# Cutting the 576 tokens of every weight product into 256 and 320 columns instead of 288 and 288

## The chip, the cores and the metric

The kernel runs on one core of a Trainium2 chip. The metric is the device time of one execution in microseconds. TensorE (PE) multiplies, and loads its stationary operand by separate weight loads (PEld in the profile); VectorE (DVE) and ScalarE (ACT) do elementwise work and are the only ones that read PSUM here; GpSimd (POOL) does small elementwise work in SBUF and issues some DMAs; SyncE (SP) issues the rest.

## What is computed

One layer of a streaming encoder for two groups of requests that share the weights: 512 tokens of a prompt (`TP`) and 64 of a sample (`TS`), so `T` = 576 tokens of width 1024. Cut to what matters:

```
def trunk(x, c, ...):                       # for the prompt and for the sample
    hn = rmsnorm(x, norm1_g) * (1 + sc1) + sh1
    proj = hn @ w_in                        # 1024 x 9232
    ya = (pb * causal_dwconv(pc * ph)) @ w_a_out
    q, k, v = silu(causal_dwconv(qkv))      # width 4
    o, s = gated_delta_rule(q, k, v, g, beta, s0)   # chunks of 64 tokens, 8 heads
    yb = (rmsnorm(o) * silu(z)) @ w_b_out
    x = x + gt1 * ((sigmoid(ga) * ya + sigmoid(gb) * yb) @ w_o)
    hn = rmsnorm(x, norm2_g) * (1 + sc2) + sh2
    x = x + gt2 * (relu(hn @ w_ff1) ** 2 @ w_ff2)   # 4096 wide
    return rmsnorm(x, final_g) * (1 + scf) + shf
```

All tensors are float32. The modulations sc, sh and gt come from small products of silu(c) with ada_w.

## The kernel before, in words

**Layout.** Activations lie feature-major: 128 features on the partitions, the 576 tokens along the row, prompt first (columns 0 to 511), sample behind it (512 to 575). A weight product computes one tile of 128 output features for all tokens; there are 160 of them (`N_ALL`), numbered n = 0 to 159: 24 for q, k and v, 32 mixed with the delta rule, 16 behind it, 8 each for `w_a_out`, `w_b_out` and `w_o`, and 64 for the two feed-forward layers.

**Split precision.** Each float32 operand is cut into a high and a low part of type fp32r, and a product is the sum of three: w_hi\*a_hi, w_hi\*a_lo, w_lo\*a_hi. A weight tile is 8 blocks (`KT`) of 128x128. Functions `products` and `two_products` therefore issue, for each block k and each of the three pairs, two matmuls: h = 0 writes tokens 0 to 287 to PSUM bank 2b of `gp`, h = 1 writes tokens 288 to 575 to bank 2b+1, both from column 0 of the bank (`HALF` = 288). That is 8 x 3 x 2 = 48 matmuls for a product, each with a weight load of its own, and 7680 in all. `gp` has four banks; b = n % 2 says which two a product uses. `two_products` (two places: products 0 and 1, and 96 and 97) runs two products side by side while their operand is still being made, at the first place with the small gate products `gate_rows` (L637, 64 columns of weights) between.

**Evacuation.** ACT waits for `tile_done`, copies the two banks to SBUF and so counts up `bank_free`; product n+2 waits for that count, and for `w_lo_done`. Two forms: `qkv_in` (24 products) writes into the padded row `xp` of a convolution, with a gap of three columns between prompt and sample, by three ACTIVATEs (0 to 287, 288 to 511, 512 to 575: L1003 to L1005). `evac` (136 products, L1047) writes all 576 tokens by one ACTIVATE, whose access pattern is 2 runs of 288 on both sides (`bank`, `halves`). After either, `w_split` (L912) makes w_hi of the weights two products on, and DVE's `lo_split` (L1234) makes w_lo.

**Order.** It is written out by hand in each engine's program. SP loads weight tiles four ahead (`w_raw`). The products of the delta rule (turn, step_p, step_x and so on, in `dp`) are put between the parts of weight products in `mixed`; products of ada_w are put between others in `ada_late`. Streams of weight products in hardware loops (`pe.Fori`) stand alone: q, k, v (products 4 to 19), `w_a_out`, and the feed-forward layers.

```
for wp, ap in ((w_hi, hi), (w_hi, lo), (w_lo, hi)):
    for h in range(2):
        last = T_.matmul(gp[:, 2 * b + h, 0:HALF], wp[:, b, k, :],
                         ap[:, k, h * HALF:(h + 1) * HALF], ...)
```

Of the kernel before, what the change touches and what calls it, by code (L numbers as in the profile page):

```python
# [27 lines left out]
ACT = mybir.ActivationFunctionType  # L28
# [4 lines left out]
TP, TS = 512, 64  # L33
T = TP + TS
HALF = T // 2
CH = 64
NCH = T // CH
H = 8
# [62 lines left out]
def build(nc, t_in, t_out):  # L101
# [3 lines left out]
    def sb(name, shape, dt=F32, at=None):  # L105
        size = 4
        for s in shape[1:]:
            size *= s
        size = -(-size // 32) * 32
        if at is None:  # L110
            at = cur[0]
            cur[0] += size
        return nc.alloc_sbuf_tensor_at(name, shape, dt, offset=at)
# [30 lines left out]
    ones = sb("ones", [P, P])  # L144
    id64 = sb("id64", [P, CH])
    neg = sb("neg", [P, CH])
    lvl = sb("lvl", [P, LEVELS, CH])
    vecs = sb("vecs", [P, NVEC])
# [11 lines left out]
    xp = sb("xp", [P, 2, 584], at=r_xp)  # L160
# [4 lines left out]
    x_tok = sb("x_tok", [P, 5, D], at=r_ds)  # L165
    ab_raw = sb("ab_raw", [P, KT, CH], at=r_ds + 20480)
    ab_hi = sb("ab_hi", [P, KT, CH], F32R, at=r_ds + 22528)
    ab_lo = sb("ab_lo", [P, KT, CH], F32R, at=r_ds + 24576)
# [34 lines left out]
    gp = nc.alloc_psum_tensor("gp", [P, 4, 512], F32)  # L203
# [10 lines left out]
    S = {}  # L214
# [322 lines left out]
    def _(pe):  # L537
        T_ = nc.tensor

        def products(n, b, hi, lo, ready=None, start=0, k0=0, k1=KT):  # L540

            if k0 == 0:
                pe.wait_ge(S["w_lo_done"], n + 1)
                pe.wait_ge(S["bank_free"], n + 1)
            for k in range(k0, k1):
                if ready:
                    pe.wait_ge(S[ready], start + k + 1)
                for wp, ap in ((w_hi, hi), (w_hi, lo), (w_lo, hi)):
                    for h in range(2):
                        last = T_.matmul(gp[:, 2 * b + h, 0:HALF], wp[:, b, k, :],  # L550
                                         ap[:, k, h * HALF:(h + 1) * HALF],
                                         start=(k == 0 and wp is w_hi and ap is hi),
                                         stop=(k == KT - 1 and wp is w_lo))
            if k1 == KT:
                last.then_inc(S["tile_done"], 1)

        def two_products(n, hi, lo, ready, start, also=None):

            lag = 4
            for step in range(KT + lag):  # L560
                if step < KT:
                    pe.wait_ge(S[ready], start + step + 1)
                    if also:
                        also(step)
                for b, k in ((0, step), (1, step - lag)):
                    if not 0 <= k < KT:
                        continue
                    if k == 0:
                        pe.wait_ge(S["w_lo_done"], n + b + 1)
                        pe.wait_ge(S["bank_free"], n + b + 1)  # L570
                    for wp, ap in ((w_hi, hi), (w_hi, lo), (w_lo, hi)):
                        for h in range(2):
                            last = T_.matmul(gp[:, 2 * b + h, 0:HALF], wp[:, b, k, :],  # L573
                                             ap[:, k, h * HALF:(h + 1) * HALF],
                                             start=(k == 0 and wp is w_hi and ap is hi),
                                             stop=(k == KT - 1 and wp is w_lo))
                    if k == KT - 1:
                        last.then_inc(S["tile_done"], 1)
# [13 lines left out]
        for g in range(3):  # L592
            n = min(P, NVEC - g * P)
            last = T_.transpose(B0[:, g * P:g * P + n], vrows[0:n, g, :], ident[0:n, 0:n])
# [5 lines left out]
        def sums(f, name, a, b, n=0):  # L600
            pe.wait_ge(S[name], n + f + 1)
            for h, bank in enumerate((a, b)):
                last = T_.matmul(bank[:, 0:HALF], ones[:, :], acc[:, f % 2, h * HALF:(h + 1) * HALF],  # L603
                                 start=(f == 0), stop=(f == KT - 1))
            last.then_inc(S["ss_all"], 1)

        for f in range(KT):
            b = f % 2
# [25 lines left out]
        def gate_rows(k):  # L634
            for wp, ap in ((ab_hi, a_hi), (ab_hi, a_lo), (ab_lo, a_hi)):
                for h, bank in enumerate((B1, B2)):
                    last = T_.matmul(bank[0:CH, 0:HALF], wp[:, k, :], ap[:, k, h * HALF:(h + 1) * HALF],  # L637
                                     start=(k == 0 and wp is ab_hi and ap is a_hi),
                                     stop=(k == KT - 1 and wp is ab_lo))
            if k == KT - 1:  # L640
                last.then_inc(S["ab_ready"], 1)

        two_products(0, a_hi, a_lo, "h_ready", 0, gate_rows)
        for n in (2, 3):
            products(n, n % 2, a_hi, a_lo)
        with pe.Fori(1, NQKV // 4 - 1) as i:
            for j in range(4):
                products(4 * i + j, j % 2, a_hi, a_lo)
# [8 lines left out]
        for n in range(NQKV - 4, NQKV):  # L657
            products(n, n % 2, a_hi, a_lo)
            if n == NQKV - 4:
                squares(0)  # L660

                pe.wait_ge(S["ab_rows"], 1)
                pe.wait_ge(S["row_a"], 3)
                pe.wait_ge(S["pool_ready"], 1)
                for c in range(NCH):
                    for p in range(2):
                        sel = ident[:, :].rearrange("p (q r) -> p q r", q=4)[:, 0:3, p:H:2]
                        last = T_.matmul(B2[64 * p:64 * p + 64, 12 * c:12 * c + 12], rows[:, c * CH:(c + 1) * CH], sel,
                                         start=True, stop=True)
                last.then_inc(S["tok_t"], 1)  # L670
# [196 lines left out]
        for n in range(N_WO, N_WO + KT):  # L867
            products(n, n % 2, a_hi, a_lo, "y_split", 0)
            if n == N_WO + 1:
                ada_columns(B3, mrow_l, 6)  # L870
        total(0)
        two_products(N_FF, a_hi, a_lo, "h_ready", KT)
        ada_late(3, 0)
        ada_late(3, 1)
# [17 lines left out]
        for t in range(5):  # L892
# [5 lines left out]
            for f in range(KT):  # L898
                last = T_.transpose(gp[0:rows_n, 2 * (t % 2) + f // 4, (f % 4) * P:(f % 4 + 1) * P],
                                    y_fm[:, f, t * P:t * P + rows_n], ident[:, :])  # L900
# [4 lines left out]
    def _(act):  # L905
        AC = nc.scalar.activation
        ch = Chain(act, S["act_own"])

        def w_split(n, group, j):

            act.wait_ge(raw_full[j], 16 * (group + 1))
            AC(w_hi[:, j % 2, :, :], w_raw[:, j, :, :], ACT.Copy).then_inc(S["w_hi_done"], 1)  # L912

        def bank(b):
            return gp[:, 2 * b:2 * b + 2, 0:HALF]

        def halves(t):
            return t.rearrange("p (h c) -> p h c", h=2)


        act.wait_ge(S["vecs_done"], 1)
        for g, name in enumerate(("c_p", "c_s")):
            a0 = VEC[name][0]
            last = AC(c_act[:, :, g], vecs[:, a0:a0 + KT], ACT.Silu)
        last.then_inc(S["c_act"], 1)
        for f in range(KT):
            b = f % 2
# [70 lines left out]
        def qkv_in(n, group, j):  # L998

            b = j % 2  # L1000
            act.wait_ge(S["tile_done"], n + 1)
            act.wait_ge(S["tails_done"], n + 1)
            AC(xp[:, b, 3:3 + HALF], gp[:, 2 * b, 0:HALF], ACT.Copy)  # L1003
            AC(xp[:, b, 3 + HALF:3 + TP], gp[:, 2 * b + 1, 0:TP - HALF], ACT.Copy)
            AC(xp[:, b, 6 + TP:6 + T], gp[:, 2 * b + 1, TP - HALF:HALF], ACT.Copy).then_inc(S["bank_free"], 1)  # L1005
            w_split(n + 2, group + (j + 2) // 4, (j + 2) % 4)

        def qkv_out(n, b):
# [4 lines left out]
        for n in range(4):  # L1013
            qkv_in(n, 0, n)
            if n:
                qkv_out(n - 1, (n - 1) % 2)
            gates(n)
# [8 lines left out]
        with act.Fori(1, NQKV // 4 - 1) as i:  # L1026
            for j in range(4):
                qkv_in(4 * i + j, i, j)
                qkv_out(4 * i + j - 1, (j - 1) % 2)
        for j in range(4):  # L1030
            n = NQKV - 4 + j
            qkv_in(n, n // 4, j)
            qkv_out(n - 1, (j - 1) % 2)
            if j == 1:
                ln_exp()
                chunk_norms(0)
# [6 lines left out]
        def evac(n, b, out, func=ACT.Copy, scale=1.0, also=None, value=0):  # L1043
            act.wait_ge(S["tile_done"], n + 1)
            if also:
                act.wait_ge(S[also], value)
            AC(halves(out), bank(b), func, scale=scale).then_inc(S["bank_free"], 1)  # L1047

        def chunk_decay(c):
            act.wait_ge(S["dd_done"], c + 1)  # L1050
# [47 lines left out]
        for j, steps in enumerate(((1, 2), (3, 4), (5,), ())):  # L1098
            n, t = N_TAIL + j, j // 2
# [41 lines left out]
        with act.Fori(0, 2) as i:  # L1141
            for j in range(4):
                n, b = N_WA + 4 * i + j, j % 2
# [5 lines left out]
        with act.Fori(0, 2) as i:  # L1149
            for j in range(4):  # L1150
                n, b = N_WB + 4 * i + j, j % 2
# [14 lines left out]
        for t in range(KT):  # L1166
            n, b = N_WO + t, t % 2
# [27 lines left out]
        for t in range(KT):  # L1195
            n, b = N_ALL - KT + t, t % 2
# [458 lines left out]
```

## Time and profile before

| | |
|---|---|
| median of 3 runs | 1343.66 us (1343.45 to 1346.63) |
| the profiled execution: its time | 1341.15 us |
| the profiled execution: its span, first to last instruction | 1339.4 us |
| granted TensorE clock, mean | 0.986 of full |
| busy: PE, weight loads | 1292.5 us (96%), 1204.7 us (90%) |
| busy: DVE, ACT, POOL | 605.5 us (45%), 467.7 us (35%), 126.6 us (9%) |
| share of the chain that ended last, by engine | PE 92%, ACT 3%, DVE 3%, issue 1% |
| share of that chain, by line | L550 (matmuls of `products`) 74% |
| DMA | 136.78 MB, mean 102 GB/s |

Durations of matmuls in the profile contain their latency, so that neighbours overlap; how fast matmuls follow each other is read from their starts, or from the length of a stretch and the number in it. "Idle before" is time in which the engine had nothing under way.

### The profile page before, as it was taken

The numbers are of one execution on the slowest core, as the hardware profiler recorded it, in microseconds if no ns is written. First come the engines' busy times: TensorE is split into PE (matmuls) and PEld (weight loads), VectorE is DVE, ScalarE is ACT, GpSimd is POOL, SyncE is SP. The second block draws the span as 40 slices with busy tenths as digits, with TensorE's granted clock in tenths as the row PEclk, the third lists the DMA queues.
The fourth block names the chain that finished last, engine by engine and source line by source line (L and its number), as shares of the span: only waits on it lengthen the run. The fifth ranks groups of instructions, "written<-read, shape, count | busy, mean of one in ns | idle before, by whom it ended". The sixth has DMA issues, their size and how long they took to land.

```text
span 1339.4 us, 28025 instructions
## 1 busy us (share of the span) xinstructions
PE 1292.5 (96%) x11337; PEld 1204.7 (90%) x11337; DVE 605.5 (45%) x884; ACT 467.7 (35%) x799; POOL 126.6 (9%) x274
## 2 busy tenths in 40 slices
PE   6899998999999999999999999979999999999996
PEld 3799997888888888989899988978999999999995
DVE  2586665534544454453114544463343333343344
ACT  3573343322231332233324333353332233232234
POOL 3011122112112211220000000000000000000000
PEclk9899998999999999999999999989999999999997
DMA  9533331312222121133852276226322232223212
GB/s 339 162 88 84 89 86 51 88 39 63 70 70 55 52 82 47 55 102 104 259 190 78 78 243 222 78 64 200 100 78 79 81 91 80 79 80 91 81 33 73
DMA packets 178803, 136.78 MB, mean 102 GB/s; under 512 B 6330, under 2 KB 170524, under 8 KB 174392
## 3 DMA queue, kind: packets, MB, share of 16 engines
q1 hardware_dynamic: 174728, 109.11, 27.4%
q0 software_dynamic: 4016, 26.83, 5.8%
q8 instruction: 44, 0.72, 0.2%
q14 instruction: 15, 0.12, 0.0%
HBM read 129.99 MB, written 5.93 MB: 101 GB/s over the span
## 4 chain that ended last, share of the span: by engine, by line
PE 92%; ACT 3%; DVE 3%; issue 1%; DMA 0%; SPq 0%; POOL 0%; DVEq 0%; POOLq 0%
PE gp L550 74%; PE dp L706 2%; PE dp L719 2%; PE dp L835 2%; PE dp L720 2%; PE gp L573 2%; PE dp L654 1%; PE dp L603 1%; PE dp L686 1%; PE dp L758 1%; ACT o_sq L1063 1%; PE dp L734 1%; PE dp L749 1%; PE dp L739 1%; PE dp L585 1%
## 5 line engine op out<-in xcount | busy, mean ns | idle before, releaser
L550 PE MATMUL gp<-a_hi,w_hi 128*128 128x288 f32 x1856 | 416.0, 306 | 2.4 <-DVE a_lo L1497 2.2
L550 PE MATMUL gp<-a_hi,w_lo 128*128 128x288 f32 x1856 | 396.2, 295 | 0.0
L550 PE MATMUL gp<-a_lo,w_hi 128*128 128x288 f32 x1856 | 395.5, 295 | 0.0
L550 PEld LDWEIGHTS gp<-a_hi,w_hi 128*128 128x128 f32 x1856 | 295.6, 189 | 32.4 <-issue 24.8
L550 PEld LDWEIGHTS gp<-a_lo,w_hi 128*128 128x128 f32 x1856 | 298.5, 189 | 0.0
L550 PEld LDWEIGHTS gp<-a_hi,w_lo 128*128 128x128 f32 x1856 | 298.0, 189 | 0.0
L1234 DVE TENSOR_TENSOR w_lo<-w_raw,w_hi 128x1024 fp32r<-128x1024 f32 x160 | 196.1, 1226 | 138.0 <-ACT w_hi L912 136.0
L1047 ACT ACTIVATE xp<-gp 128x576 f32<-128x576 f32 x112 | 73.0, 652 | 375.7 <-PE gp L550 366.6
L912 ACT ACTIVATE w_hi<-w_raw 128x1024 fp32r<-128x1024 f32 x160 | 168.7, 1055 | 0.0
L550 PE MATMUL gp<-f_hi,w_hi 128*128 128x288 f32 x512 | 109.7, 296 | 0.0
L550 PE MATMUL gp<-f_hi,w_lo 128*128 128x288 f32 x512 | 109.6, 296 | 0.0
L550 PE MATMUL gp<-f_lo,w_hi 128*128 128x288 f32 x512 | 109.6, 296 | 0.0
L1579 DVE SCALAR_TENSOR_TENSOR xT<-xp,mod,xT 128x512 f32 (+1 forms) x64 | 30.3, 515 | 125.0 <-ACT xp L1047 125.0
L1055 ACT ACTIVATE p<-dp 128x256 f32<-128x256 f32 x45 | 17.4, 387 | 195.8 <-PE dp L706 195.8
L550 PEld LDWEIGHTS gp<-f_lo,w_hi 128*128 128x128 f32 x512 | 82.5, 189 | 0.0
L550 PEld LDWEIGHTS gp<-f_hi,w_lo 128*128 128x128 f32 x512 | 82.5, 189 | 0.0
L550 PEld LDWEIGHTS gp<-f_hi,w_hi 128*128 128x128 f32 x512 | 82.5, 189 | 0.0
L1414 DVE TENSOR_TENSOR mm<-mm,dp 128x512 f32<-128x512 f32 (+1 forms) x45 | 28.5, 633 | 113.1 <-PE dp L720 113.1
L1571 DVE SCALAR_TENSOR_TENSOR acc<-xp 128x576 f32<-128x576 f32 x32 | 24.3, 758 | 121.0 <-ACT xp L1047 121.0
L1331 DVE SCALAR_TENSOR_TENSOR acc<-xp,vecs,acc 128x579 f32<-128x579 f32 x72 | 59.2, 822 | 7.8 <-DVE acc L1329 0.2
L495 POOL TENSOR_TENSOR nb<-at,lvl 128x256 f32<-128x256 f32 x54 | 40.1, 763 | 139.9 <-DVE qkt L1394 78.2
L720 PE MATMUL dp<-mm,p 64*64 64x64 f32 x720 | 43.2, 219 | 0.0
(240 smaller groups left out, 1309.8 us busy)
## 6 DMA issues: line engine op xcount, KB each, us to landing
w_raw<-in_w_in SPq DMA_DIRECT2D x72, 512.0 KB, 3.8
w_raw<-in_w_ff SPq DMA_DIRECT2D x64, 512.0 KB, 3.9
ada_w<-in_ada_w POOLq DMA_DIRECT2D x16, 1024.0 KB, 5.4
ada_w<-in_ada_w SPq DMA_DIRECT2D x8, 1024.0 KB, 12.1
ada_w<-in_final_ada_w POOLq DMA_DIRECT2D x8, 1024.0 KB, 5.3
egs<-gate_e SPq DMA_DIRECT2D x9, 512.0 KB, 3.5
w_raw<-in_w_a_out SPq DMA_DIRECT2D x8, 512.0 KB, 3.8
w_raw<-in_w_b_out SPq DMA_DIRECT2D x8, 512.0 KB, 3.9
```

The source lines that it names most:

```text
L495: pool.tensor_tensor(nb[:, l % 3], at_[:, :, :], m, ALU.mult).then_inc(S["nb_done"], 1)
L550: last = T_.matmul(gp[:, 2 * b + h, 0:HALF], wp[:, b, k, :], ap[:, k, h * HALF:(h + 1) * HALF], start=(k == 0 and wp is w_hi and ap is hi) ...
L573: last = T_.matmul(gp[:, 2 * b + h, 0:HALF], wp[:, b, k, :], ap[:, k, h * HALF:(h + 1) * HALF], start=(k == 0 and wp is w_hi and ap is hi) ...
L706: last = T_.matmul(B3[b, hp * CH:(hp + 1) * CH], nb[b, l % 3, hp, :], mm[b, 0, hp, :], start=True, stop=True)
L719: T_.matmul(B2[b, hp * CH:(hp + 1) * CH], mm[b, 1, hp, :], p1[b, hp, :], start=True, stop=True)
L720: last = T_.matmul(B2[b, (HP + hp) * CH:(HP + hp + 1) * CH], p1[b, hp, :], mm[b, 1, hp, :], start=True, stop=True)
L912: AC(w_hi[:, j % 2, :, :], w_raw[:, j, :, :], ACT.Copy).then_inc(S["w_hi_done"], 1)
L1047: AC(halves(out), bank(b), func, scale=scale).then_inc(S["bank_free"], 1)
L1234: TT(w_lo[:, j % 2, :, :], w_raw[:, j, :, :], w_hi[:, j % 2, :, :].bitcast(F32), ALU.subtract)\
L1331: ins = STT(acc[:, b, 0:W], xp[:, b, tap:tap + W], cw[:, tap, ds(n, 1)], acc[:, b, 0:W], ALU.mult, ALU.add)
L1414: TT(mm[:, g:2], mm[:, g:2], B2[:, g * HP * CH:].rearrange("p (g h i) -> p g h i", h=HP, i=CH), ALU.add)\
L1579: last = STT(xT[:, t, c], xp[:, b, c], mod_c(t, g), xT[:, t, c], ALU.mult, ALU.add)
```

## The change

Every weight product cuts its tokens at column 256 instead of 288. The first piece (256 tokens) is written to columns 256 to 511 of bank 2b, the second (320 tokens) to columns 0 to 319 of bank 2b+1, so that the 576 results of a product lie in one run over the border of the two banks. `bank(b)` is now a view of that run, `evac` reads and writes it as plain rows of 576, and `qkv_in` needs two ACTIVATEs (the prompt's 512 columns, the sample's 64) instead of three. The gate products, the sums of squares and the transposes keep their halves of 288 or their tiles.

```diff
+CUT = 256
+PARTS = ((0, CUT, 512 - CUT), (CUT, T, 0))
...
                 for wp, ap in ((w_hi, hi), (w_hi, lo), (w_lo, hi)):
-                    for h in range(2):
-                        last = T_.matmul(gp[:, 2 * b + h, 0:HALF], wp[:, b, k, :],
-                                         ap[:, k, h * HALF:(h + 1) * HALF],
+                    for h, (c0, c1, at) in enumerate(PARTS):
+                        last = T_.matmul(gp[:, 2 * b + h, at:at + c1 - c0], wp[:, b, k, :],
+                                         ap[:, k, c0:c1],
                                          start=(k == 0 and wp is w_hi and ap is hi),
                                          stop=(k == KT - 1 and wp is w_lo))
...
         def bank(b):
-            return gp[:, 2 * b:2 * b + 2, 0:HALF]
-
-        def halves(t):
-            return t.rearrange("p (h c) -> p h c", h=2)
+            return gp[:, 2 * b:2 * b + 2, :].rearrange("p h c -> p (h c)")[:, 512 - CUT:512 - CUT + T]
...
-            AC(xp[:, b, 3:3 + HALF], gp[:, 2 * b, 0:HALF], ACT.Copy)
-            AC(xp[:, b, 3 + HALF:3 + TP], gp[:, 2 * b + 1, 0:TP - HALF], ACT.Copy)
-            AC(xp[:, b, 6 + TP:6 + T], gp[:, 2 * b + 1, TP - HALF:HALF], ACT.Copy).then_inc(S["bank_free"], 1)
+            AC(xp[:, b, 3:3 + TP], bank(b)[:, 0:TP], ACT.Copy)
+            AC(xp[:, b, 6 + TP:6 + T], bank(b)[:, TP:T], ACT.Copy).then_inc(S["bank_free"], 1)
...
-            AC(halves(out), bank(b), func, scale=scale).then_inc(S["bank_free"], 1)
+            AC(out, bank(b), func, scale=scale).then_inc(S["bank_free"], 1)
```

The same edit of the loop over h stands in `two_products`. PE's instructions around the first weight products, in `two_products`: `gp` is the PSUM tile of weight products, `dp` that of all others; `x2` stands for two alike in a row. Before:

```order
L637 MATMUL dp<-a_hi,ab_lo 64x288 x2
L573 MATMUL gp<-a_hi,w_hi 128x288 x2
L573 MATMUL gp<-a_lo,w_hi 128x288 x2
L573 MATMUL gp<-a_hi,w_lo 128x288 x2
L573 MATMUL gp<-a_hi,w_hi 128x288 x2
```

Now:

```order
L639 MATMUL dp<-a_hi,ab_lo 64x288 x2
L575 MATMUL gp<-a_hi,w_hi 128x256
L575 MATMUL gp<-a_hi,w_hi 128x320
L575 MATMUL gp<-a_lo,w_hi 128x256
L575 MATMUL gp<-a_lo,w_hi 128x320
L575 MATMUL gp<-a_hi,w_lo 128x256
L575 MATMUL gp<-a_hi,w_lo 128x320
```

No matmul moved, and there are as many as before; their lengths alternate. ACT's instructions for one product in the loop over q, k and v, where the evacuation is followed by w_hi of a later product and the SiLU of an earlier one. Before:

```order
L1003 ACTIVATE xp<-gp 128x288
L1004 ACTIVATE xp<-gp 128x224
L1005 ACTIVATE xp<-gp 128x64
L912 ACTIVATE w_hi<-w_raw 128x1024
L1010 ISA
L1010 ACTIVATE qkv<-acc 128x512
```

Now:

```order
L1002 ACTIVATE xp<-gp 128x512
L1003 ACTIVATE xp<-gp 128x64
L914 ACTIVATE w_hi<-w_raw 128x1024
L1008 ISA
L1008 ACTIVATE qkv<-acc 128x512
```

One ACTIVATE of three is gone there; the rest stands in the same order.

## Rows read from the trace of the kernel before

**Rows 1.** The page: busy time (share of the span) and instructions of each engine.

```profile
span 1339.4 us, 28025 instructions
...
PE 1292.5 (96%) x11337; PEld 1204.7 (90%) x11337; DVE 605.5 (45%) x884; ACT 467.7 (35%) x799; POOL 126.6 (9%) x274
```

**Rows 2.** The page, the chain that ended last: share of the span by engine.

```profile
PE 92%; ACT 3%; DVE 3%; issue 1%; DMA 0%; SPq 0%; POOL 0%; DVEq 0%; POOLq 0%
```

**Rows 3.** The chain in order of time: start us, us, what.

```profile
78.40 106.36 PE gp L550 x816
...
639.35 6.58 PE gp L550 x48
...
720.62 57.85 PE gp L550 x432
...
1008.97 307.20 PE gp L550 x2304
```

**Rows 4.** Waits of PE: line waited for: us in total, times, longest us.

```profile
PE gp L573 <- DVE a_lo L1283: 6.2, 2, 5.5
PE dp L681 <- POOL vc L483: 5.5, 1, 5.5
...
PE gp L550 <- DVE w_lo L1234: 0.2, 1, 0.2
```

**Rows 5.** Timeline of PE, slow clock from 720.6, full from 723.8: start us, us, what, xcount.

```profile
722.20 0.68 PE L550 MATMUL gp<-a_hi,w_hi 128*128 128x288 f32 x2
722.68 0.68 PE L550 MATMUL gp<-a_lo,w_hi 128*128 128x288 f32 x2
...
723.97 0.42 PE L550 MATMUL gp<-a_lo,w_hi 128*128 128x288 f32 x2
724.23 0.42 PE L550 MATMUL gp<-a_hi,w_lo 128*128 128x288 f32 x2
```

**Rows 6.** Timelines of PE and of its weight loads after a wait, in `two_products`.

```profile
900.07 0.53 PE L573 MATMUL gp<-a_hi,w_hi 128*128 128x288 f32 x2 [0.62 <-DVE a_lo L1283]
900.44 0.42 PE L573 MATMUL gp<-a_lo,w_hi 128*128 128x288 f32 x2
900.70 0.42 PE L573 MATMUL gp<-a_hi,w_lo 128*128 128x288 f32 x2
...
900.57 0.32 PEld L573 LDWEIGHTS gp<-a_hi,w_lo 128*128 128x128 f32 x2
```

**Rows 7.** Timeline of PE, gate products with 64 columns of weights.

```profile
51.14 0.42 PE L637 MATMUL dp<-a_lo,ab_hi 128*64 128x288 f32 x2
51.40 0.42 PE L637 MATMUL dp<-a_hi,ab_lo 128*64 128x288 f32 x2
51.66 0.43 PE L573 MATMUL gp<-a_hi,w_hi 128*128 128x288 f32 x2
```

**Rows 8.** Weight loads by line: durations ns min/median/max, first and last start us, forms.

```profile
L550 PEld LDWEIGHTS gp<-f_hi,w_hi x512: 187/188/192, 1008.7 to 1315.2; 128*128 128x128 f32 x171
...
L637 PEld LDWEIGHTS dp<-a_lo,ab_hi x16: 133/134/223, 43.9 to 60.0; 128*64 128x64 f32 x16
```

**Rows 9.** Timeline of ACT in the loop over q, k and v.

```profile
103.67 0.41 ACT L1003 ACTIVATE xp<-gp 128x288 f32<-128x288 f32 x1 [3.85 <-PE gp L550]
103.98 0.35 ACT L1004 ACTIVATE xp<-gp 128x224 f32<-128x224 f32 x1
104.22 0.23 ACT L1005 ACTIVATE xp<-gp 128x64 f32<-128x64 f32 x1
104.32 1.07 ACT L912 ACTIVATE w_hi<-w_raw 128x1024 fp32r<-128x1024 f32 x1
105.27 0.64 ACT L1010 ACTIVATE qkv<-acc 128x512 f32 x1
105.79 0.27 ACT L1011 ACTIVATE qkv<-acc 128x64 f32 x1
```

**Rows 10.** ACT by line and form: xcount, busy us, mean ns, idle before us.

```profile
L1047 ACT ACTIVATE xp<-gp 128x576 f32<-128x576 f32 x112 | 73.0, 652 | 375.7 <-PE gp L550 366.6 <-PE gp L573 5.3 <-issue 3.8
...
L1059 ACT ACTIVATE vn<-dp 128x512 f32<-128x512 f32 x9 | 5.4, 598 | 36.1 <-PE dp L749 36.1
```

More of the change, by code:

```diff
@@ L571, in two_products @@
                     for wp, ap in ((w_hi, hi), (w_hi, lo), (w_lo, hi)):
-                        for h in range(2):
-                            last = T_.matmul(gp[:, 2 * b + h, 0:HALF], wp[:, b, k, :],
-                                             ap[:, k, h * HALF:(h + 1) * HALF],
+                        for h, (c0, c1, at) in enumerate(PARTS):
+                            last = T_.matmul(gp[:, 2 * b + h, at:at + c1 - c0], wp[:, b, k, :],
+                                             ap[:, k, c0:c1],
                                              start=(k == 0 and wp is w_hi and ap is hi),
```

## The prediction

> **What bounds the kernel now.** I read the page's busy times first: PE is busy 96% of a span of 1339.4 us, the others 45% and less [rows 1]. The chain that ended last says the same in another way: 92% of it is PE [rows 2], and in order of time it consists of long uninterrupted runs of weight matmuls [rows 3]. The waits of PE say what could be won elsewhere: the largest in the middle of the program are one of 5.5 us for DVE and one of 5.5 us for POOL, and weight products waited for their operand w_lo 0.2 us in all; a wait for ACT's evacuation isn't among them [rows 4]. So the time is the number of weight matmuls, 7680, times the distance from one start to the next (the pitch), plus what stands between them. Whoever changes the matmuls' lengths has to ask one thing: is the pitch proportional to the columns, is part of it fixed, or does something else set it?
>
> **The pitch before.** The run of 2304 matmuls takes 307.20 us, 133.3 ns each. The run of 432 from 720.62 on has its first 3.2 us at the slow clock; the run of 816 takes 106.36 us, 130.3 ns each, with one pause at its start [rows 3]. A product of 48 between other work takes 6.58 us, 137 ns each with its start. At full clock after 723.97 two matmuls are 0.26 us apart, 130 ns each [rows 5]. So the same matmul has two pitches, **130.0 and 133.3 ns**, and a run keeps one of them. The 130.0 hold for the runs of 816 and of 432, together 1248 matmuls; I take 133.3 for the other 6432.
>
> 288 columns at 2.4 GHz are 120 ns, so 10 to 13.3 ns come on top. At the slow clock (1.2 GHz) two matmuls are 0.48 us apart [rows 5], 240 ns each, which is exactly 288/1.2: there, nothing comes on top.
>
> **Part 1: the lengths.** 3840 pairs of 288+288 columns become 3840 pairs of 256+320. The sum of columns is 576 either way, and so is the number of matmuls and of weight loads. Where the pitch is columns/2.4 plus a fixed part c, a pair costs 240 + 2c before and after; where it is proportional to the columns, likewise. In both the term is **0**. The 256-column piece costs 106.7 + 10 to 13.3 = 117 to 120 ns, the 320-column piece 133.3 + 10 to 13.3 = 143 to 147 ns.
>
> The term is no longer 0 if the short piece meets a floor. The candidate is the weight load. After a wait, the first pair starts 0.37 us before the second, where it is 0.26 later on [rows 6]: the first load lies bare there, about 0.107 us. The loads' durations say the same: 188 ns for 128 columns, 134 for 64, so 54 ns for 64 columns and 107 to 108 for 128 [rows 8]. In a run each load begins 0.13 us before its own matmul (900.57 and 900.70, rows 6), one pitch, so as soon as the matmul before it has begun. A matmul then can't follow sooner than the load's 107 ns and what the handover takes; with some 3 ns for that, an estimate (the rows are rounded to 10), 110. 117 is above it: no floor is met, by 7 ns. For the other bound: the shortest pitch that a load of 128 columns is seen to keep up with in a run is 130 ns [rows 5], so the trace excludes no floor between 110 and 130. What speaks against one near 130 is that matmuls behind loads of only 64 columns keep the same pitch, 0.26 us for two [rows 7]: what sets 130 isn't the load. I take 110, that is a term of 0, because it comes from the load's own length; the other end is (130 - 116.7) x 3840 = +51 us.
>
> The Trainium skill, page TensorE: Matmul & The Clock Gate, section Back-to-back issue gap, gives N/2.4 + 2.5 ns for a warm matmul. By that formula 288 columns would take 122.5 ns, and 256 would take 109.2, just under the load's 110, so that the change would cost 0.8 ns x 3840 = 3 us. The rows show 130.0 and 133.3 where the formula has 122.5, so for this operand type it is short by 7.5 to 10.8 ns, and the measured part decides.
>
> **Part 2: evacuations in `qkv_in`.** Before, from the start of L1003 to that of the next instruction 0.31 + 0.24 + 0.10 = 0.65 us [rows 9]. After: one of 512 and one of 64. The SiLU of 512 columns has its successor 0.52 us after its start [rows 9]; a PSUM read of 512 columns lasts 598 ns against 641 for that [rows 10, 9], so 0.48 to 0.52, plus 0.10 for the 64: 0.58 to 0.62 us. ACT saves 0.03 to 0.07 us a product, 24 times, 0.7 to 1.7 us of ACT's time. On the path it is worth **0**: ACT had been idle 3.85 us before [rows 9], and PE waits for `bank_free` nowhere [rows 4].
>
> **Part 3: `evac`.** One ACTIVATE of 576 columns stays one of 576 columns: 652 ns [rows 10]. By columns and fixed cost nothing changes, 136 times. If the step between two runs had cost something, the read might get shorter by some ns; that counts only where ACT stands on the chain (3%, rows 2), so between 0 and -1 us. I take **0**. The border of two banks inside one read is new, but the neighbouring product writes the other two banks.
>
> **Sum.** 0 + 0 + 0 on the profiled execution's 1341.15 us. It lies 2.5 us under the median of 1343.66, and no term is proportional to that, so the forecast is the median less a fraction for ACT: **1343.5 us**. About 0.3%, 4 us, is what a measurement can tell from no change; that is only 1 ns for a pair of matmuls, so the forecast "same" is a claim about single nanoseconds.
>
> **Rivals.**
> *The pitch falls to 130.0 nearly everywhere (faster).* The extra 3.3 ns aren't in the columns: the same instructions run with and without them [rows 3]. Which of the two a run falls into is set at its start, and matmuls of alternating lengths follow another rhythm. If all took the shorter form, 6432 x 3.33 = -21 us: 1322. Against: nothing in the rows shows why it should, and it can also go by parts. 0.20.
> *Columns count in blocks of 64 (faster).* 133.3 ns is just what 320 columns take at 2.4 GHz; 288 would be 4.5 blocks rounded to 5. With 256 and 320 nothing is rounded, a pair takes 240 to 247 instead of 266.7: -20 to -26 ns x 3840 = -77 to -100 us, 1244 to 1267. Against: 1248 matmuls run at 130.0, under the rounded value. 0.06.
> *The short piece meets a floor (slower).* The load of 128 columns and what hangs on it needs longer than 110 ns behind a matmul's start: then the 256-column piece is stretched to the floor, while the 320-column piece, longer than before, gives nothing back. It decides from 117 ns upward. At a floor of 123, midway to 130, +6.3 x 3840 = +24 us: 1368; at 130, +51: 1395. For it: the loads are busy 90% of the span [rows 1] and nothing in the trace is faster than 130. Against: rows 7. 0.20.
> *The added 3.3 ns become more frequent (slower).* If alternating lengths lock all runs into the 133.3 form, 1248 x 3.33 = +4 us; if the short, crowded pieces double it, +2 to +3 ns on most matmuls, +13 to +20 us: 1357 to 1364. 0.12.
> *The change doesn't do what it says.* The order of the built program shows the 256s and 320s and the missing ACTIVATE, so I give this nothing.
>
> **How the numbers follow.** Lengths neutral, 0.42, gives 1343.5, within 4 us but for a small rest: same 0.40. Faster: 0.20 + 0.06 + a rest of 0.02 = 0.28. Slower: 0.20 + 0.12 = 0.32. The range goes from 1321 (all runs at 130.0) to 1375 (a floor of about 125 ns). It leaves out the blocks of 64 (0.06) and the upper part of the floor (0.10).
>
> **What would show it.** In the profile after, a run of 2304 weight matmuls still takes 307 us; below 300 the faster rivals hold, above 310 the slower ones. The starts tell them apart: distances near 117 to 120 and 143 to 147 mean that lengths are neutral, 123 to 130 beside 143 a floor, 240 to 247 for a pair the blocks. PE's waits show no ACT evacuation; ACT's group of 128x288, 128x224 and 128x64 is replaced by 598 ns and 230 ns; the group of L1047 stays at 652 ns. A wait of PE for ACT or DVE in a run of products would prove my account of the path wrong.

## The result and the profile after

The change makes the kernel slower, by little but measurably: 1345.82 us median of 20 runs (1344.50 to 1347.25) against 1343.47 us of 20 runs of before (1340.50 to 1346.63), ratio 1.0019, 95% interval 1.0012 to 1.0026. The forecast was 1343.5. The profiled execution took 1344.56 us, its span is 1342.8.

The page of the change, first the busy times, then groups of instructions (busy us, mean ns, idle before):

```profile
span 1342.8 us, 28001 instructions
...
PE 1293.5 (96%) x11337; PEld 1205.4 (90%) x11337; DVE 605.7 (45%) x884; ACT 466.7 (35%) x775; POOL 126.2 (9%) x274
...
L1045 ACT ACTIVATE xp<-gp 128x576 f32<-128x576 f32 x112 | 73.0, 652 | 376.1 <-PE gp L552 367.1
```

As many matmuls as before, 24 ACT instructions fewer, and the large evacuation lasts 652 ns as in [rows 10]. The chain in order of time has the lines that answer to [rows 3]:

```profile
78.81 109.07 PE gp L552 x816
190.74 19.41 PE gp L552 x144
...
650.88 6.59 PE gp L552 x48
...
696.25 19.39 PE gp L552 x144
...
837.17 13.00 PE gp L552 x96
...
1013.93 307.23 PE gp L552 x2304
```

The run of 2304 is unchanged to 0.03 us: 133.3 ns a matmul, 266.7 a pair. The run of 816 took 106.36 us and takes 109.07: it was at 130.0 ns and is at 133.3. A single product of 48 went from 6.58 to 6.59 us. In PE's timeline (start us, us) the pairs of the run of 816 are 0.26 to 0.27 us apart. A row `x2` is one piece of 256 and one of 320 under the name of the first. The list of PE's waits has no evacuation by ACT:

```profile
99.98 0.43 PE L552 MATMUL gp<-a_lo,w_hi 128*128 128x256 f32 x2
100.24 0.43 PE L552 MATMUL gp<-a_hi,w_lo 128*128 128x256 f32 x2
100.51 0.43 PE L552 MATMUL gp<-a_hi,w_hi 128*128 128x256 f32 x2
...
1099.77 0.31 PE L552 MATMUL gp<-a_lo,w_hi 128*128 128x320 f32 x1
1099.92 0.43 PE L552 MATMUL gp<-a_hi,w_lo 128*128 128x256 f32 x2
```

The row at 1099.77 holds a 320 alone, and the next matmul starts 0.15 us behind it. The single records of the trace tell more: in the run of 2304 the next matmul starts 118 ns behind a 256 and 148 or 149 ns behind a 320.

### The profile page after: what moved, and what is told of

Its sections match the earlier page's. It is cut to its first block, busy times and chain, and to the rows that moved or that the text cites. A ratio compares the mean times of both kernels' runs of the same rounds, so it can differ in the third digit from the quotient of the medians.

```text
span 1342.8 us, 28001 instructions
## 1 busy us (share of the span) xinstructions
PE 1293.5 (96%) x11337; PEld 1205.4 (90%) x11337; DVE 605.7 (45%) x884; ACT 466.7 (35%) x775; POOL 126.2 (9%) x274
## 4 chain that ended last, share of the span: by engine, by line
PE 92%; ACT 3%; DVE 3%; issue 1%; DMA 0%; SPq 0%; POOL 0%; DVEq 0%; POOLq 0%
PE gp L552 74%; PE dp L708 2%; PE dp L721 2%; PE dp L837 2%; PE dp L722 2%; PE gp L575 2%; PE dp L656 1%; PE dp L688 1%; PE dp L605 1%; ACT o_sq L1061 1%; PE dp L760 1%; PE dp L736 1%; PE dp L751 1%; PE dp L741 1%; PE dp L587 1%
## 5 line engine op out<-in xcount | busy, mean ns | idle before, releaser
L552 PE MATMUL gp<-a_hi,w_hi 128*128 128x256 f32 x1856 | 417.9, 307 | 2.8 <-DVE a_lo L1495 2.7
L552 PE MATMUL gp<-a_lo,w_hi 128*128 128x256 f32 x1856 | 398.2, 296 | 0.0
L552 PE MATMUL gp<-a_hi,w_lo 128*128 128x256 f32 x1856 | 398.0, 296 | 0.0
L552 PEld LDWEIGHTS gp<-a_hi,w_hi 128*128 128x128 f32 x1856 | 307.6, 190 | 33.1 <-issue 24.8
L552 PEld LDWEIGHTS gp<-a_hi,w_lo 128*128 128x128 f32 x1856 | 313.0, 189 | 0.0
L552 PEld LDWEIGHTS gp<-a_lo,w_hi 128*128 128x128 f32 x1856 | 312.9, 189 | 0.0
L552 PE MATMUL gp<-f_lo,w_hi 128*128 128x256 f32 (+1 forms) x512 | 109.7, 296 | 0.0
L552 PE MATMUL gp<-f_hi,w_lo 128*128 128x256 f32 (+1 forms) x512 | 109.7, 296 | 0.0
L552 PE MATMUL gp<-f_hi,w_hi 128*128 128x256 f32 (+1 forms) x512 | 109.7, 296 | 0.0
L552 PEld LDWEIGHTS gp<-f_hi,w_lo 128*128 128x128 f32 x512 | 86.1, 188 | 0.0
```

What stands on the lines that cost most here:

```text
L552: last = T_.matmul(gp[:, 2 * b + h, at:at + c1 - c0], wp[:, b, k, :], ap[:, k, c0:c1], start=(k == 0 and wp is w_hi and ap is hi), stop=(k ...
```

## The experiments

Three theories stood at the start. *Lengths*: pieces of 256 and 320 can't take the 130.0 ns form. *Placement*: the results' run over two banks, or its reading, costs. *Chance*: a run's form is luck, and the first profile of before had some.

**Placement without the lengths.** `CUT = 288` in the changed kernel, nothing else.

> The change's placement over the border of two banks and its two ACTIVATEs in qkv_in, but with pieces of 288 and 288. If the lengths cost (lengths theory): as before, 1343 us, some runs of weight matmuls at 130.0 ns each, the run of 816 in about 106.4 us. If the placement or the evacuation costs: 1346 us, the run of 816 in 109 us. If it is chance which form a run takes: anything, without a tie to the edit.

Measured: 1343.91 us against 1343.76, ratio 0.9997 (0.9988 to 1.0006). Placement and the two ACTIVATEs cost nothing that eleven runs show, so the lengths do. But in this profile the run of 816 took 109.05 us, without any change of length: chance has a part.

**Lengths without the new evacuation.**

```diff
-            AC(xp[:, b, 3:3 + TP], bank(b)[:, 0:TP], ACT.Copy)
+            AC(xp[:, b, 3:3 + HALF], bank(b)[:, 0:HALF], ACT.Copy)
+            AC(xp[:, b, 3 + HALF:3 + TP], bank(b)[:, HALF:TP], ACT.Copy)
```

> The change with 256 and 320, but the evacuation in qkv_in by three ACTIVATEs of 288, 224 and 64 again. Lengths theory: 1346 us as the change, 266.7 ns a pair everywhere. If the two-ACTIVATE evacuation over the border costs: 1343 us.

Measured: 1345.45 us, ratio 1.0008 (0.9999 to 1.0017), the run of 816 in 109.06 us. The time is that of the change; its interval just reaches no change.

**The long piece first.** `CUT = 320`.

> The change with the long piece first: 320 and 256. Lengths theory: 1346 us, starts 149 and 117 ns apart, 266.7 a pair, whichever comes first. If the order of lengths matters (the short one's load hides worse behind one than the other): a pair of 261 or of 270 and more, 7680/2 pairs, so -20 or +13 us and more.

Measured: 1345.89 us, ratio 1.0013 (1.0004 to 1.0022), 109.06 us and 307.20 us for the two runs. Order plays no part for these lengths.

**The kernel before, profiled again,** three times.

> The kernel before, profiled again. If a run's form is set by the program: the run of 816 again in 106.4 us (130.0 ns each), the runs of 2304 and 384 again at 133.3, time within 0.1% of before. If it is chance at each start: other runs at 130.0 than in the first profile, and a span that differs by 3.3 ns for each matmul that changed form.

> The kernel before, a third profile. If the 130.0 ns form of a run of 288-column matmuls is a matter of chance at its start: in this or the next profile a run of 816 or 432 at 130.0 (106.1 us for 816 instead of 108.8). If the first profile was a rarity, neither has one.

> The kernel before, a fourth profile. As for the third: by chance at a run's start, one of the two has a run at 130.0 ns a matmul; if the first profile was a rarity, neither.

The run of 816 in the chains of the second, third and fourth profile:

```profile
77.96 109.06 PE gp L550 x816
...
722.97 59.35 PE gp L550 x432
```
```profile
79.65 106.36 PE gp L550 x816
```
```profile
78.94 106.35 PE gp L550 x816
```

With the first profile that is 130.0 ns in three of four; with `CUT = 288`, which has the same lengths, three of five. The run of 432 had 57.85 us in the first profile and 59.34 or 59.35 in the others; only the first shows it at 130.0. So the same program draws one form or the other for these two runs, and the form is there a few pairs behind the run's start. It isn't a free draw at every start, though. All other runs of 96 matmuls and more (96, 144, 288, 384, 2304) stood at 133.3 in all five profiles, beside the starts. They follow directly on other work of PE, while PE had been waiting for DVE ahead of the runs of 816 and 432, here in the first profile:

```profile
77.14 1.22 DVE w_lo L1234
...
78.40 106.36 PE gp L550 x816
...
719.72 0.77 DVE a_lo L1497
```

That the wait is what leaves the form open is not shown: nobody moved one. The 11 timed runs of the second profile's kernel had a median of 1342.80 us, ratio 0.9995 (0.9986 to 1.0004), as no change should.

**The change, profiled again.**

> The changed kernel, a second profile. If pieces of 256 and 320 have only the form of 266.7 ns a pair: all long runs at that, the run of 816 in 109.0 us again. If chance decides here too, one may run at 260.

Measured: every long run at 266.7 a pair again. With the kernels with three ACTIVATEs and with 320 first, that is four profiles with pieces of 256 and 320 and no run at 260.

**Is the pitch columns or a floor?** The first kernel shortens the second piece: `c1 = 512` in all but the first of a product's 24 pairs (tokens 512 to 575 get one partial product of 24). The second computes 320 and 320 columns, `PARTS = ((0, 320, 32), (256, T, 0))`, and reads each bank from column 32.

> 256 and 256 columns in all but the first of a product's 24 pairs; tokens 512 to 575 get only the first of the 24 partial products. Floor theory (no matmul stream of this kind goes under 133.3 ns each, whatever its length): a pair still takes 266.7 ns, the run of 2304 still 307 us, 1343 us. Column theory (columns/2.4 + 13.3 ns): a pair takes 240, the run of 2304 some 278 us, the kernel some 95 us less, 1250.

> 320 and 320 columns in every pair: 32 tokens are computed in both pieces, their second results aren't read or overwrite nothing. Column theory: a pair takes 293.3, the run of 2304 338 us, some +100 us in all, 1445. Floor theory with an array time of 261 for 576 columns, so 10.4 ns beside the columns: 287.5 a pair, above the floor, +80 us, 1425.

Measured: 1253.41 us and 1445.06 us, ratios 0.9334 (0.9317 to 0.9352) and 1.0758 (1.0738 to 1.0778). The run of 2304 in each chain:

```profile
951.92 277.77 PE gp L554 x2304
```
```profile
1083.44 337.93 PE gp L552 x2304
```

337.93 / 2304 = 146.7 ns. In the first kernel, 48 second pieces still have 320 columns, 48 x 26.7 ns = 1.28 us: (277.77 - 1.28) / 2304 = 120.0. Both are columns/2.4 + 13.3 ns to the tenth: the column theory holds, and a floor of 133.3 for every matmul falls. For equal pieces of 256 and of 320 there is no shorter form in these profiles.

**Where the weight load binds.** `CUT = 192` and `CUT = 64`.

> 192 and 384 columns. If a matmul can follow the one before after 110 ns because of its load: the short piece 110 or more, the long one 160 + 10, a pair 280 and more, +50 us, 1395. If the load takes no part: 266.7 a pair, 1346. Column theory without a load floor: 93 and 173.

> 64 and 512 columns. With a load floor of 110: 110 + 223 = 333 a pair, +255 us, 1600. Without one: 266.7 a pair. If short matmuls of this operand type cost more than their columns for another reason, the short piece is above 110.

Measured: 1421.92 us and 1632.25 us, ratios 1.0576 (1.0549 to 1.0603) and 1.2153 (1.2120 to 1.2186).

```profile
1063.22 334.10 PE gp L552 x2304
```
```profile
1215.84 394.26 PE gp L552 x2304
```

A pair takes 290.0 and 342.2 ns in these runs. With 192 and 384 there is a second form as well: the runs of 912, 288 and 384 take 284.4, as the first of them shows (129.71 / 912 = 142.2 ns a matmul):

```profile
66.81 129.71 PE gp L552 x912
```

Less the long piece by the formula (384/2.4 + 13.3 = 173.3, 512/2.4 + 13.3 = 226.7) 116.7 (111.1 in the second form) and 115.5 are left for the short one, whether it has 192 columns or 64. This is a subtraction, and the starts split the pair otherwise. With 64 and 512 (timelines of PE and of its weight loads, each `x2` two with the same operands):

```profile
1300.24 0.48 PE L552 MATMUL gp<-a_lo,w_hi 128*128 128x512 f32 x1
1300.56 0.50 PE L552 MATMUL gp<-a_hi,w_lo 128*128 128x64 f32 x2
1300.56 0.19 PEld L552 LDWEIGHTS gp<-a_hi,w_lo 128*128 128x128 f32 x1
1300.67 0.42 PEld L552 LDWEIGHTS gp<-a_hi,w_hi 128*128 128x128 f32 x2
```

In the single records the next matmul starts 30 ns behind a 64 and 313 ns behind a 512, and 88 ns behind a 192 and 202 behind a 384. So a matmul does start sooner behind another than a load lasts. It is the loads that keep a distance: one begins with the short piece, the second 108.3 ns behind it in both kernels, and the next pair's first one 233.9 ns (with 512 columns) or 181.7 ns (with 384; 176.1 in the second form) behind that. The long piece's columns are 213.3 or 160 ns at 2.4 GHz, so a pair is 108.3 + long/2.4 + 16 to 22 ns. The load's own length is there, 108.3 where I had worked out 107 and taken 110 with the handover; why 16 to 22 ns follow the long piece is open. For 256 and 320 that sum is 258 to 263 ns, an estimate, under the 266.7 measured, so the load doesn't seem to set this pair.

**Other cuts of the same 576.** The change differs from them in one number. `CUT = 272` came first.

> 272 and 304 columns. If the pitch is columns/2.4 + 13.3: starts 126.7 and 140 apart, 266.7 a pair, 1346 us. If lengths count in steps of 32 (272 as 288, 304 as 320): 133.3 + 146.7 = 280 a pair, +51 us. If lengths that are no multiple of 64 can leave the 13.3 for 10 ns: some runs at 260 a pair, 1343 us.

Measured: 1335.64 us, ratio 0.9939 (0.9922 to 0.9957), faster than both kernels, and with a pitch that none of the expectations had. The run of 816 in 107.72 us, that of 2304 in 303.38: 131.7 ns a matmul, 263.3 a pair, in all long runs. It made the single length the question.

> 280 and 296 columns. If lengths are taken in blocks and what is left over to 64 or 32 columns can be shared with the next matmul: like 272 and 304 between 260 and 263.3 a pair, 1325 to 1336 us. If only 272 and 304 have their 263.3: 266.7 a pair, 1345 us.

> 264 and 312 columns. If the remainder to 16 columns sets it (264 and 280 have the same): the same pitch as 280 and 296. If it is how unlike the two lengths are: nearer to 256 and 320, 265 to 266.7 a pair.

> 284 and 292 columns. Nearly alike: if likeness sets it, as 288 and 288, 266.7 with runs at 260. If the remainder sets it, another value than 280's, between 260 and 266.7.

> 304 and 272 columns, the long one first. If each length has its own cost: 263.3 a pair as 272 and 304, 1336 us. If the order matters (the short load behind the long matmul of the same weights): another value.

> 284 and 292 columns again, in more rounds. If the short form is this length's own: all long runs at 260 ns a pair in this profile too, 1323 to 1325 us, ratio to before 0.985. If it was chance at the starts: some run at 266.7, as with 280 and 264, and single times 7 to 10 us up.

> 268 and 308 columns. If the power of two that divides the lengths decides (64 or more: 266.7 always; 16: 263 to 265; 8: 260 or 266.7 by chance; 4: 260): 260 a pair in all runs, 1324 us, as 284 and 292. If near-equal lengths decide: worse than 284, 1330 to 1345 us.

The run of 2304 in the chains of 264, 284 (the second time), 280, 304 and 268:

```profile
1003.17 299.55 PE gp L552 x2304
```
```profile
1000.63 299.54 PE gp L552 x2304
```
```profile
1004.48 307.21 PE gp L552 x2304
```
```profile
1012.47 305.68 PE gp L552 x2304
```
```profile
1009.20 304.66 PE gp L552 x2304
```

| first, second piece | ns a pair in long runs | median us | ratio to before |
|---|---|---|---|
| 64, 512 | 342.2 | 1632.25 | 1.2153 (1.2120 to 1.2186) |
| 192, 384 | 290.0 in the run of 2304, 284.4 in others | 1421.92 | 1.0576 (1.0549 to 1.0603) |
| 256, 320 (the change) | 266.7 | 1345.82 | 1.0019 (1.0012 to 1.0026) |
| 264, 312 | 260, one run of five 266.7 | 1325.51 | 0.9860 (0.9843 to 0.9876) |
| 268, 308 | 264.4 | 1338.91 | 0.9964 (0.9951 to 0.9978) |
| 272, 304 | 263.3 | 1335.64 | 0.9939 (0.9922 to 0.9957) |
| 280, 296 | 260 or 266.7 | 1335.06 | 0.9903 (0.9870 to 0.9937) |
| 284, 292 | 260 in all of 144 and more | 1323.92, 1324.56 | 0.9852 (0.9835 to 0.9868), 0.9860 (0.9845 to 0.9875) |
| 288, 288 (before) | 266.7, some runs 260 | 1343.47 | |
| 304, 272 | 265.3 | 1340.28 | 0.9972 (0.9960 to 0.9985) |
| 320, 256 | 266.7 | 1345.89 | 1.0013 (1.0004 to 1.0022) |

280 and 296 show the chance openly: in the profile three long runs at 260 and two, the run of 2304 among them, at 266.7, and single times of 1325.96 and 1327.48 beside 1335.06 to 1335.77. My expectations by remainders all fell in the end: "the power of two that divides the lengths" was made from 264 to 304 and fails at 268, which should have run like 284. The order of the pieces plays a part here as it didn't with 256 and 320: 272 and 304 take 263.3 ns a pair, 304 and 272 take 265.3. "Nearly alike" fails as well, since 264 and 312 do as well as 284 and 292. Even 284 and 292 have more than one form: a run of 96 matmuls took 12.64 us in the first profile, 263.3 ns a pair, and 12.80 in the second, 266.7:

```profile
623.84 12.80 PE gp L552 x96
```

**A kernel that beats both** is the change with `CUT = 284`: 1324 us in two sets of runs, 1.4 to 1.5% under before, with every long run at 260 ns a pair in both profiles. Its page says where the time went; DVE's time stayed, PE's busy time fell by 18.5 us against before [rows 1]:

```profile
PE 1274.0 (96%) x11337; PEld 1186.9 (90%) x11337; DVE 605.5 (46%) x884; ACT 465.9 (35%) x775; POOL 127.0 (10%) x274
```

## Why the prediction was right or wrong

**"In both the term is 0" (part 1)** is the step that failed. As a statement on columns it held: equal pieces of 256 and of 320 run at columns/2.4 + 13.3, and 266.7 a pair is what 288 and 288 have as well in their common form. It failed on the 1248 matmuls that I had counted at 130.0. I took the fixed part c of a pitch to be the same before and after, and let them keep their 10 ns, though I gave no reason why another length should. The 256 and 320 took 13.3 on the mean in every long run of all four profiles. That is 2.7 us for the run of 816 (106.36 to 109.07), in three of before's four profiles, and 1.5 us for the run of 432 (57.85 against 59.35), in one of four: 0.75 x 2.7 + 0.25 x 1.5 = 2.4 us on the mean, an estimate, since four profiles are few for the two shares.

**A second part I hadn't seen: starts.** Before's common form isn't even: in the single records the starts follow each other by 131, 131, 132 and 140 ns over and over, so that pairs take 262 and 272 ns by turns, where the short form has 128 and 132. The timeline of before shows the two steps, 0.28 and 0.26 us:

```profile
1099.72 0.43 PE L550 MATMUL gp<-a_hi,w_lo 128*128 128x288 f32 x2
1100.00 0.42 PE L550 MATMUL gp<-a_hi,w_hi 128*128 128x288 f32 x2
1100.26 0.43 PE L550 MATMUL gp<-a_lo,w_hi 128*128 128x288 f32 x2
```

Behind an interruption about four pairs of 261 to 265 ns come before the first step of 140; pairs of 256 and 320 are at 266 to 267 from the second one on. Between the starts of the two chain pieces x144, where the products mixed with the delta rule come in short pieces, before takes 692.23 - 187.63 = 504.60 us, and 504.69 to 504.93 in its other profiles; the change takes 696.25 - 190.74 = 505.51, 505.46 in its second profile, and the kernel with three ACTIVATEs 505.37: +0.7 us. Piece by piece, 62 of 12 matmuls went from 1.783 to 1.788 us, and with all 160 pieces that makes the 0.7; with `CUT = 288` they have the times of before.

```profile
189.88 19.39 PE gp L550 x144
...
694.57 19.38 PE gp L550 x144
```

These are the second profile of before. The whole stretch is not as clean as its pieces: it took 504.07 us with `CUT = 288` and 504.23 with 320 first. A stretch at the slow clock falls into it in all of them, and it lies 1.3 us or more earlier with 288, and is half as long with 320 first (mean granted clock of the 21 us around it 0.92, against 0.84 in before and the change). From the x96 behind it to the run of 2304, the change takes another 0.1 us more.

Against it stands about -0.7 us: in every profile of before PE runs 3.4 us at the slow clock behind the wait of 2.2 us for a_lo, as in [rows 5] from 720.62; in both profiles of the change it doesn't. No tie to the lengths shows: by the granted clock it happened with 320 first (0.91 from 715 to 735 us), and didn't with 288 in the new placement (1.00). The change's timeline there:

```profile
724.68 0.51 PE L552 MATMUL gp<-a_hi,w_hi 128*128 128x256 f32 x2 [2.20 <-DVE a_lo L1495]
725.02 0.43 PE L552 MATMUL gp<-a_lo,w_hi 128*128 128x256 f32 x2
```

The second profile of before takes 836.16 - 722.97 = 113.19 us from that start to the x96 of the chain, the change 837.17 - 724.68 = 112.49. In sum 2.4 + 0.7 + 0.1 - 0.7 = 2.5 us, against 2.35 measured between the medians. They agree more closely than the terms allow: the shares rest on four profiles, and whether the other executions of the change skip the slow stretch too isn't known. The mean granted clock of the 20 was 0.986 to 0.991, that of the profiled one 0.991.

**Parts 2 and 3 (evacuation, 0 and 0)** were right: 288 with the new placement has the time of before, and the two ACTIVATEs last 598 and 220 ns (I had 598 and 230). ACT's busy time fell by 1.0 us, within my 0.7 to 1.7, and PE waits for neither.

**The floor rival (slower, 0.20)** was wrong here, right in kind. The load does bind with shorter pieces: at 192 columns the pair costs 18 to 23 ns more, at 256 nothing; between the two no length was run. Its price was too high for a reading that I had missed. I wrote that nothing in the trace was faster than 130 ns and that it excluded no floor between 110 and 130. But the trace of before has transposes with a load of 128 columns each, four in 0.44 us:

```profile
262.14 0.60 PE L681 MATMUL dp<-ident,kq 128*128 128x128 f32 x4
262.58 0.60 PE L683 MATMUL dp<-ident,vc 128*128 128x128 f32 x4
```

That is 109 ns each. Their operands are float32 and not fp32r, and their loads last 141 ns and not 188, so it is no proof, but it spoke against a floor near 130. My other sign, distances of 143 to 147 ns behind the long piece, was off by little: they are 148 or 149, with 118 behind the short one.

**"The added 3.3 ns become more frequent" (slower, 0.12)** is what happened, and its first branch, "1248 x 3.33 = +4 us", named the right mechanism and has its size to within a factor of two; I gave it too little weight beside the neutral case, and took for 1248 matmuls what is 816 in two of four profiles, 1248 in one and none in one.

**"The pitch falls to 130.0 nearly everywhere" (faster, 0.20)** gave 1322 us. It doesn't happen with this cut but does with the one at 284, at 1324. **"Blocks of 64" (faster, 0.06)** is wrong: 256 alone runs at 120.0, not at 106.7.

The Trainium skill's N/2.4 + 2.5 ns (page TensorE: Matmul & The Clock Gate, section Back-to-back issue gap) is there the gap of an isolated matmul, which my prediction left out; where a weight load stands before each matmul, as here, the same section has both set the distance. Set against the rows once more: in such a stream equal lengths of 256 and 320 have N/2.4 + 13.3.

The range of 1321 to 1375 holds the result, and +0.19% lies inside what I had called the same; as a sign, the forecast of no change was wrong.

## What stays open

What makes a run take 260 or 266.7 ns a pair isn't settled. It isn't placement, evacuation or the sum of columns, and for equal lengths of 256 and 320 it doesn't occur. It depends on the two lengths, on their order for 272 and 304 but not for 256 and 320, and, for 288/288, 280/296, 264/312, 192/384 and in short runs 284/292, on something that differs from run to run at its start. With 288/288 only the two runs behind a wait for DVE ever differed, but with 280/296 and 192/384 runs that follow directly on other work have both forms too. No rule that I tried on the lengths holds for all cuts.

## What to carry to other kernels

A mean pitch of a matmul hides forms: divide each long run of the chain by its count, and if the same instruction shows two values, ask for each edit of its length which of them the new length can have. Where hundreds of matmuls follow each other and the total of columns is given, try a few cuts near the half; here one number was worth 1.5%. Profile the unchanged kernel several times before a difference of 0.2% is put down to an edit.

## What was not expected of the hardware

Matmuls of this kind (128x128 fp32r weights, a load for each) cost columns/2.4 + 13.3 ns at full clock for equal lengths of 256 and 320, but pairs of 284 and 292 cost 260 ns in long runs, 10 ns beside the columns of each. Of two pieces with the same 576 columns the pair's time ranges over 260, 263.3, 264.4, 265.3 and 266.7 ns as the cut moves by 4 to 16 columns. The same instructions keep one of two pitches for up to 2304 matmuls (280 and 296: 260 and 266.7 ns a pair in one profile). Where one piece of a pair has 64 or 192 columns, the pair takes 108.3 ns from its first load of 128 columns of weights to the second, and then the long piece's columns/2.4 and 16 to 22 ns more.
